# Sample-state matrix memory in two half-size buffers instead of one, in an mLSTM and gated-conv decoder step

## The chip, the cores and the metric

One Trainium2 chip, 8 cores, one launch of the same program on every core with different data. There is no traffic between cores. The metric is the device time in microseconds of the slowest core.

## The reference, cut to what matters

One decoder layer for a prompt (4 sequences of 2048 tokens) and for a decode batch of 128 samples with 4 new tokens each. One head group of the layer is an mLSTM with 4 heads of 256: each sample carries a matrix memory C (4 heads x 256 x 256, float32, 1 MB) and a normaliser n (4 x 256). With b, a, inter, wc, dc from the gates:

```python
    def step(carry, xs):
        C, n, m = carry
        ...
        s = jnp.einsum('bhtd,bhsd->bhts', qq, kk) * dw
        num = jnp.einsum('bhts,bhse->bhte', s, vv) + inter[..., None] * jnp.einsum('bhtd,bhde->bhte', qq, C)
        den = jnp.sum(s, axis=-1) + inter * jnp.einsum('bhtd,bhd->bht', qq, n)
        h = num / jnp.maximum(jnp.abs(den), jnp.exp(-mt))[..., None]
        ...
        C_new = dc[..., None, None] * C + jnp.einsum('bhs,bhsd,bhse->bhde', wc, kk, vv)
        n_new = dc[..., None] * n + jnp.einsum('bhs,bhsd->bhd', wc, kk)
```

So for the samples the kernel must read C and n of each, multiply the sample's queries with them, and write back the decayed C and n plus an outer product of keys and values.

## The kernel before, in words

Each core takes 16 of the 128 samples (64 tokens) and half a prompt sequence (with some work repeated as warm-up). Five passes go over token tiles: two "pre" passes, then "main", "mains" and "main". Only the pass "mains" (the fourth) has the sample tokens. A pass does, in order: layer norm and transposes, gates (line 508), the mLSTM heads (lines 729 to 796), in "mains" the sample-state loop (lines 800 to 836), the gated convolution (line 838), the output projection, the feed-forward up and down projections.

The order on every engine is the order of the program text. The helper class appends each instruction to its engine's list, and ahead of it a wait for every buffer it depends on. One buffer object (a whole tile) is the unit of a dependence: a write to any part of C0f waits for all earlier readers and writers of C0f. A wait is an instruction of its own in the engine's list (emitted at line 205), so an engine that waits does nothing behind the wait. All plain loads and stores are issued by SyncE (SP), from one list of this kind (line 171), so a load that stands behind a store in the text is issued after that store has been issued.

The sample-state loop has 16 iterations, one per sample b, with these steps and lines:

- 804, SP: load of C0f (128 partitions x 4 heads x 2 halves of the key dimension x 256 float32, 1 MB) from DRAM. It needs the last reader of C0f, which is the store of the sample before.
- 805, VectorE (DVE): copy n into the 257th column. 807, ScalarE (ACT): cast of all of C0f to bf16 (C0b, 2056 columns).
- 808, DVE: Qm, the queries with all other samples masked to zero.
- 814, TensorE (PE): 8 matmuls of 257 columns, two for each head, accumulated over all 16 samples in the PSUM buffers PA[0] to PA[3].
- 818 to 823, for each head: DVE makes kwm (masked keys), PE makes two outer products (recorded at line 372, the helper mm) into PA[4] and PA[5], DVE does C0f = decay x C0f + PSUM for both (line 823).
- 826, ACT: copy the 257th column out to n (the tile n0T, which is also the output tile sn_o).
- 827, SP: store of C0f, 1 MB, to DRAM (o_sC).

After the loop the four heads are finished (line 829 and the helper finalize), o_sn and o_sm are stored, and the convolution's weights are loaded from the cache (wb<-wcache, SP) behind them in SP's list.

Of the kernel before, what the change touches and what calls it, by code (L numbers as in the profile page):

```python
# [6 lines left out]
F32 = mybir.dt.float32  # L7
BF16 = mybir.dt.bfloat16
ALU = mybir.AluOpType
# [7 lines left out]
NH = 4  # L17
# [3 lines left out]
TS = 64  # L21
# [7 lines left out]
C_BMREP, C_BM = 896, 1920  # L29
# [215 lines left out]
def build():  # L245
# [13 lines left out]
    C0_d = din("C0", [16, 4, 256, 256]); n0T_d = din("n0T", [128, 128])  # L259
# [20 lines left out]
    with ExitStack() as st:  # L280
        P = Prog(nc, st)
        CON = P.sbuf("con", [128, NCON], F32)
# [14 lines left out]
        n0T = P.sbuf("n0T", [128, 16, 4, 2], F32)  # L297
        sconv_o, sfc_o, sn_o = sconvT, sfcT, n0T
# [3 lines left out]
        dcrs = P.sbuf("dcrs", [128, 4, 16], F32)  # L302
# [4 lines left out]
        xn = P.sbuf("xn", [128, D], BF16)  # L307
        stt = P.sbuf("stt", [128, 4, 6], F32)
        mv = P.sbuf("mv", [128, 4], F32)
        lnst = [P.sbuf("lnst%d" % i, [128, 2, 256], F32) for i in range(2)]  # L310
        etmp = [P.sbuf("etmp%d" % i, [128, 512], F32) for i in range(2)]
        brep = etmp
        qTs = P.sbuf("qTs", [128, 8, TS], BF16)
# [9 lines left out]
        yT = P.sbuf("yT", [128, KC, NTOK], BF16)  # L323
        sT = P.sbuf("sT", [128, KC, 209], BF16, at=yT.off)
        kw = P.sbuf("kw", [128, 1, NTL, 256], BF16)
        vext = P.sbuf("vext", [128, 1, NTL, 257], BF16)
        SwT = P.sbuf("SwT", [128, 128], BF16)
        Bs = P.sbuf("Bs", [128, 257], F32)
        numx = P.sbuf("numx", [128, 257], F32)
        hn = P.sbuf("hn", [128, 256], BF16)  # L330
        cbase = P.cur
        qT = P.sbuf("qT", [128, 2, NTOK], BF16)
        kT = P.sbuf("kT", [128, 2, NTOK], BF16)
        sigo = P.sbuf("sigo", [128, 2, NTOK], BF16)
        Csb = P.sbuf("Csb", [128, 512], F32)
        prod = P.sbuf("prod", [128, 520], F32)
        ctmp = P.sbuf("ctmp", [128, 512], F32)
        psx = P.sbuf("psx", [128, 16, 6], F32)
        cend = P.cur
        P.cur = cbase  # L340
        C0f = P.sbuf("C0f", [128, 4, 2, 257], F32)
        C0b = P.sbuf("C0b", [128, 4, 2, 257], BF16)
        Qm = P.sbuf("Qm", [128, 8, TS], BF16)
        kwm = P.sbuf("kwm", [TS, 256], BF16)
        zend = max(P.cur, cend)
        mixer_bufs = [yT, kw, vext, qT, kT, sigo, SwT, Bs, numx, hn, Csb, prod, ctmp, psx, C0f, C0b, Qm, kwm]
        conv_bufs = [Csb, prod, ctmp, psx]
        samp_bufs = [C0f, C0b, Qm, kwm]
        head_bufs = [qT, kT, sigo]
        P.cur = zbase  # L350
        zT = P.sbuf("zT", [128, JF, NTOK], BF16)
# [6 lines left out]
        PA = [P.psum("pa%d" % i, [128, 512], F32) for i in range(6)]  # L358
# [10 lines left out]
        def mm(ps, out_ap, pairs, reads):  # L369
            n = len(pairs)  # L370
            for i, (l, r) in enumerate(pairs):
                P.op("pe", lambda e, l=l, r=r, i=i: e.matmul(out_ap, lhsT=l, rhs=r, start=(i == 0), stop=(i == n - 1)),  # L372
                     reads=reads, writes=[ps], signal=(i == n - 1))
# [15 lines left out]
        def get_unit(pieces):  # L389
# [7 lines left out]
            else:  # L397
# [19 lines left out]
                                              op0=ALU.add, op1=ALU.mult), reads=[small], writes=[small])  # L417
# [12 lines left out]
             reads=Rt, writes=[sT])  # L430
        load_w(wg, [(0, w_in_r[:, :, 7168:7176])])
        gi_of_group = {0: 0, 1: 1, 3: 2, 4: 3}
        for u in range(24):
# [3 lines left out]
            if g in gi_of_group:  # L437
                gi = gi_of_group[g]
                for cc in range(4):
                    j = sub * 4 + cc  # L440
                    ps = nxt("a", PA)
# [4 lines left out]
                        out=modT[:, gi, j, :], in0=ps[:, 0:17], scalar1=bcol, scalar2=addc, op0=ALU.add, op1=ALU.add),  # L446
                        reads=[ps, small], writes=[modT])
            else:
# [3 lines left out]
                for smp in range(2):  # L452
                    rows = 128 if smp == 0 else TS
                    c0 = 17 if smp == 0 else 145
                    ps = nxt("a", PA)
# [3 lines left out]
                        out=Gb[0:rows, sub * 512:(sub + 1) * 512], in0=ps[0:rows, :], scalar=1.0, in1=br[0:rows, :],  # L459
                        op0=ALU.add, op1=ALU.add), reads=[ps, br], writes=[Gb])  # L460
# [223 lines left out]
        kws = P.sbuf("kws", [TS, 4, 256], BF16)  # L684
        vexts = P.sbuf("vexts", [TS, 4, 257], BF16)
# [6 lines left out]
        for pi, (kind, tok0, nt) in enumerate(passes):  # L692
# [28 lines left out]
            for (ti, rows, col0, smp) in tiles:  # L721
                ps = nxt("a", PA)
                mm(ps, ps[0:rows, 0:8], [(uT[:, k, col0:col0 + rows], wg[:, k, :]) for k in range(KC)], [uT, wg])
                P.op("dve", lambda e, ps=ps, ti=ti, rows=rows: e.tensor_tensor(out=GT[0:rows, ti, :], in0=ps[0:rows, 0:8],
                                                                              in1=small[0:rows, S_BG:S_BG + 8], op=ALU.add),
                     reads=[ps, small], writes=[GT])
                gate_math(ti, rows, smp, masked=(pre or (halo and ti == 0)))
            _ck(P, 'C_' + str(p))
            for h in range(NH):
                wb = get_unit([(0, w_in_r[:, :, 4096 + h * 256:4096 + (h + 1) * 256]), (256, w_in_r[:, :, 5120 + h * 256:5120 + (h + 1) * 256])])  # L730
                for (ti, rows, col0, smp) in tiles:
                    ps = nxt("a", PA)
                    mm(ps, ps[0:rows, :], [(uT[:, k, col0:col0 + rows], wb[:, k, :]) for k in range(KC)], [uT, wb])
                    P.op("dve", lambda e, ps=ps, ti=ti, rows=rows, h=h: e.tensor_scalar(
                        out=kw[0:rows, 0, ti, :], in0=ps[0:rows, 0:256], scalar1=gs["wc"][0:rows, ti, h:h + 1], scalar2=1.0 / 16.0,
                        op0=ALU.mult, op1=ALU.mult), reads=[ps, gs["wc"]], writes=[kw])
                    P.op("act", lambda e, ps=ps, ti=ti, rows=rows: e.copy(out=vext[0:rows, 0, ti, 0:256], in_=ps[0:rows, 256:512]),
                         reads=[ps], writes=[vext])
                if pre:
                    for (ti, rows, col0, smp) in tiles:  # L740
                        for c in range(2):
                            ps_u = nxt("a", PA)
                            mm(ps_u, ps_u[:, 0:257], [(kw[:, 0, ti, c * 128:(c + 1) * 128], vext[:, 0, ti, :])], [kw, vext])
                            P.op("dve", lambda e, ps_u=ps_u, c=c, ti=ti, h=h: e.scalar_tensor_tensor(  # L744
                                out=Cst[:, h, c, :], in0=Cst[:, h, c, :], scalar=gs["dcr"][:, ti, h:h + 1], in1=ps_u[:, 0:257],
# [6 lines left out]
                for cc in range(6):  # L752
                    wsel = wb if cc < 4 else wb2
                    wc0 = (cc % 4) * 128
                    for (b0, bn, smp) in blocks:
                        ps = nxt("a", PA)
# [11 lines left out]
                for (ti, rows, col0, smp) in tiles:  # L768
# [21 lines left out]
                    for c in range(2):  # L790
                        ps_u = nxt("a", PA)
# [8 lines left out]
            if has_s:  # L800
                P.handoff(head_bufs + conv_bufs, samp_bufs)
                accb = [PA[0], PA[1], PA[2], PA[3]]
                for b in range(16):
                    P.dma("sp", C0f[:, :, :, 0:256], C0_d[b].rearrange("h (c q) e -> q h c e", q=128), writes=[C0f])
                    P.op("dve", lambda e, b=b: e.tensor_copy(out=C0f[:, :, :, 256:257], in_=n0T[:, b, :, :].unsqueeze(3)),
                         reads=[n0T], writes=[C0f])
                    P.op("act", lambda e: e.copy(out=C0b[:, :, :, :], in_=C0f[:, :, :, :]), reads=[C0f], writes=[C0b])  # L807
                    P.op("dve", lambda e, b=b: e.tensor_tensor(out=Qm[:, :, :], in0=qTs[:, :, :],
                                                               in1=CON[:, C_BMREP + b * 64:C_BMREP + (b + 1) * 64].unsqueeze(1).to_broadcast([128, 8, TS]),
                                                               op=ALU.mult), reads=[qTs, CON], writes=[Qm])  # L810
                    for h in range(NH):
                        ps = accb[h]
                        for c in range(2):
                            P.op("pe", lambda e, ps=ps, h=h, c=c, b=b: e.matmul(ps[0:TS, 0:257], lhsT=Qm[:, 2 * h + c, :], rhs=C0b[:, h, c, :],  # L814
                                                                               start=(b == 0 and c == 0), stop=(b == 15 and c == 1)),
                                 reads=[Qm, C0b], writes=[ps], signal=(c == 1))
                    for h in range(NH):
                        P.op("dve", lambda e, h=h, b=b: e.tensor_scalar(out=kwm[:, :], in0=kws[:, h, :], scalar1=CON[0:TS, C_BM + b:C_BM + b + 1],
                                                                        scalar2=None, op0=ALU.mult), reads=[kws, CON], writes=[kwm])
                        for c in range(2):  # L820
                            ps_u = PA[4 + c]
                            mm(ps_u, ps_u[:, 0:257], [(kwm[:, c * 128:(c + 1) * 128], vexts[:, h, :])], [kwm, vexts])
                            P.op("dve", lambda e, ps_u=ps_u, c=c, h=h, b=b: e.scalar_tensor_tensor(  # L823
                                out=C0f[:, h, c, :], in0=C0f[:, h, c, :], scalar=dcrs[:, h, b:b + 1], in1=ps_u[:, 0:257],
                                op0=ALU.mult, op1=ALU.add), reads=[C0f, dcrs, ps_u, C0b], writes=[C0f])
                    P.op("act", lambda e, b=b: e.copy(out=sn_o[:, b, :, :], in_=C0f[:, :, :, 256]), reads=[C0f], writes=[sn_o])
                    P.dma("sp", o_sC[b].rearrange("h (c q) e -> q h c e", q=128), C0f[:, :, :, 0:256], reads=[C0f], is_out=True)
                for h in range(NH):
                    P.op("act", lambda e, h=h: e.activation(out=Bs[0:TS, :], in_=accb[h][0:TS, 0:257], func=AF.Copy,
                                                            scale=gs["inter"][0:TS, s_ti, h:h + 1]), reads=[accb[h], gs["inter"]], writes=[Bs])  # L830
                    P.op("dve", lambda e, h=h: e.tensor_tensor(out=numx[0:TS, :], in0=As_sb[:, h, :], in1=Bs[0:TS, :], op=ALU.add),
                         reads=[As_sb, Bs], writes=[numx])
                    finalize(h, s_ti, TS, s_col, gs["en"][0:TS, s_ti, h:h + 1])
                P.dma("sp", o_sn, sn_o[:, :, :, :].rearrange("p a b c -> p (a b c)"), reads=[sn_o], is_out=True)
                P.dma("sp", o_sm, gs["mtok"][0:TS, s_ti, :], reads=[gs["mtok"]], is_out=True)
                P.handoff(samp_bufs, head_bufs + conv_bufs)
# [166 lines left out]
```

How the kernel before makes its waits and increments, by code:

```python
        def run(eng, lst):  # L202
            for o in lst:
                if o[0] == "wait":
                    eng.wait_ge(o[1], o[2])
                else:
                    ins = o[1](eng)
                    if o[2] is not None:
                        ins.then_inc(o[2], o[3])
```

## Time and profile before

| What | us |
|---|---|
| Median of the 2 runs shown | 4751.53 |
| The 2 runs | 4674.65 and 4828.42 |
| The profiled execution, its own time | 4678.15 |
| Its span (slowest of 8 cores, first to last instruction) | 4676.5 |
| Spans of the 8 cores | 4652.4 to 4676.5 |
| Busy in the span: PE, DVE, ACT, POOL | 2443.8, 1318.5, 525.5, 410.7 |

The times of the span are counted from the first instruction of the slowest core (core 3). The profiled execution's own time is 1.65 us more than its span. In the rows below, "busy" is the time in which the engine executed the group, "idle before" is the time in which the engine stood still just ahead of an instruction of the group, and the name behind the arrow is what it stood for. SPq is SP's own queue: the entry lasts while the transfer is issued, not while it runs. A DMA's "us to landing" is from its issue to the arrival of its last completion.

### The profile page before, as it was taken

The numbers are of one execution on the slowest core, as the hardware profiler recorded it, in microseconds if no ns is written. First come the engines' busy times: TensorE is split into PE (matmuls) and PEld (weight loads), VectorE is DVE, ScalarE is ACT, GpSimd is POOL, SyncE is SP. The second block draws the span as 40 slices with busy tenths as digits, with TensorE's granted clock in tenths as the row PEclk, the third lists the DMA queues.
The fourth block names the chain that finished last, engine by engine and source line by source line (L and its number), as shares of the span: only waits on it lengthen the run. The fifth ranks groups of instructions, "written<-read, shape, count | busy, mean of one in ns | idle before, by whom it ended". The sixth has DMA issues, their size and how long they took to land.

```text
span 4676.5 us, 46539 instructions; the slowest of 8 cores (4652.4 to 4676.5 us)
## 1 busy us (share of the span) xinstructions
PE 2443.8 (52%) x15170; PEld 1335.6 (29%) x15170; DVE 1318.5 (28%) x3073; ACT 525.5 (11%) x1185; POOL 410.7 (9%) x695
## 2 busy tenths in 40 slices
PE   0313544653344445445346411274898816675986
PEld 0111322321112222222133200142564313343642
DVE  0002344221142111100432222226552242235422
ACT  0001122110001000000112200100221012102100
POOL 1110000111111111100100000001110010001001
PEclk9956766776676766777667655587999957797998
DMA  9998325897876887799512122341344322352554
GB/s 134 139 157 160 54 82 135 145 193 120 148 142 135 152 155 162 146 195 194 161 55 101 52 90 90 118 163 72 133 175 163 126 95 108 127 208 80 206 192 167
DMA packets 369946, 634.87 MB, mean 136 GB/s; under 512 B 63024, under 2 KB 324784, under 8 KB 326192
## 3 DMA queue, kind: packets, MB, share of 16 engines
q0 software_dynamic: 282512, 169.92, 28.7%
q1 hardware_dynamic: 87200, 461.98, 27.5%
q8 instruction: 129, 2.11, 0.2%
q14 instruction: 105, 0.86, 0.1%
HBM read 644.01 MB, written 157.74 MB: 171 GB/s over the span
## 4 chain that ended last, share of the span: by engine, by line
PE 44%; DMA 26%; DVE 14%; issue 8%; ACT 5%; POOL 2%; DVEq 1%; ACTq 0%; POOLq 0%; SPq 0%
PE pa L372 33%; PE pa L644 8%; DMA wb<-w_ada 6%; DMA wb<-w_up 5%; DMA wb<-w_down 3%; DMA wb<-w_in 3%; DMA wcache<-wb 2%; DMA C0f<-C 2%; ACT uT L492 2%; DVE stt L464 2%; DMA wb<-wcache 2%; DVE uT L488 2%; POOL wb L171 1%; DMA o_sC<-C0f 1%; DVE C0f L823 1%
## 5 line engine op out<-in xcount | busy, mean ns | idle before, releaser
L372 PE MATMUL pa<-uT,wb 128*128 128x384 bf16 (+1 forms) x8704 | 1229.4, 307 | 479.6 <-DMA wb<-w_up 301.0
L372 PEld LDWEIGHTS pa<-uT,wb 128*128 128x128 bf16 x8704 | 731.0, 101 | 978.5 <-issue 598.3
L644 PE MATMUL pa<-wb,zT 128*128 128x512 bf16 (+1 forms) x1760 | 417.9, 401 | 133.6 <-DMA wb<-w_down 104.3
L644 PEld LDWEIGHTS pa<-wb,zT 128*128 128x128 bf16 (+1 forms) x1760 | 179.1, 103 | 371.8 <-issue 194.2
L481 PE MATMUL pt<-identb,xn 128*128 128x128 bf16 (+1 forms) x432 | 51.3, 302 | 413.4 <-DVE xn L474 411.9
L372 PE MATMUL pa<-wb,uT 128*128 128x512 bf16 (+1 forms) x1088 | 263.1, 406 | 1.6 <-DVE Cst L744 1.5
L651 DVE TENSOR_TENSOR etmp<-pa,G 128x512 f32<-128x512 f32 x80 | 55.3, 691 | 648.9 <-PE pa L644 648.9
L644 PE MATMUL pa<-wb,yT 128*128 128x512 bf16 (+1 forms) x640 | 151.8, 401 | 71.6 <-DMA wb<-w_out 44.8
L481 PEld LDWEIGHTS pt<-identb,xn 128*128 128x128 bf16 (+1 forms) x432 | 41.2, 139 | 424.9 <-issue 424.9
L372 PE MATMUL pa<-sT,wb 128*128 128x17 bf16 x1024 | 29.6, 175 | 243.5 <-DMA wb<-w_ada 181.2
L372 PEld LDWEIGHTS pa<-wb,uT 128*128 128x128 bf16 (+1 forms) x1088 | 112.6, 105 | 146.8 <-issue 37.9
L814 PE MATMUL pa<-C0b,Qm 128*64 128x257 bf16 x128 | 30.4, 418 | 216.9 <-ACT C0b L807 216.9
L665 POOL TENSOR_TENSOR R<-R,uTf 128x2048 f32<-128x2048 f32 (+1 forms) x20 | 90.0, 4498 | 600.2 <-DVE R L663 596.6
L464 DVE BATCH_NORM_STATS2 stt<-R 128x6 f32<-128x512 f32 (+1 forms) x188 | 129.9, 691 | 41.2 <-DMA R<-xp 26.6
L895 DVE TENSOR_SCALAR abuf<-abuf,small 128x128 f32<-128x128 f32 x44 | 12.7, 288 | 433.9 <-ACT abuf L893 433.9
L893 ACT COPY abuf<-pa 128x384 f32<-128x384 f32 x132 | 63.3, 480 | 567.9 <-PE pa L372 567.9
L624 PE MATMUL pt<-identb,hn 128*128 128x128 bf16 (+1 forms) x80 | 14.4, 282 | 196.5 <-DVE hn L620 196.5
L171 POOL DMA_DIRECT2D wb<-w_in x80 | 76.6, 975 | 436.2 <-PE pa L372 387.0
L492 ACT ACTIVATE uT<-pt,modT 128x128 bf16<-128x128 bf16 x200 | 91.4, 457 | 188.5 <-DVE uT L488 171.0
L468 ACT ACT_TABLE_LOAD x6 | 7.7, 1283 | 926.8 <-DVE mv L466 926.8
L644 PEld LDWEIGHTS pa<-wb,yT 128*128 128x128 bf16 (+1 forms) x640 | 65.2, 103 | 157.6 <-issue 92.8
L372 PE MATMUL pa<-wb,sT 128*128 128x512 bf16 (+1 forms) x256 | 66.0, 419 | 77.3 <-DMA wb<-w_ada 76.2
(167 smaller groups left out, 2193.5 us busy)
## 6 DMA issues: line engine op xcount, KB each, us to landing
wb<-wcache SPq DMA_DIRECT2D x240, 1024.0 KB, 7.1
wcache<-wb SPq DMA_DIRECT2D x62, 2048.0 KB, 8.4
wb<-w_ada POOLq DMA_DIRECT2D x48, 1024.0 KB, 20.8
wb<-w_up POOLq DMA_DIRECT2D x88, 512.0 KB, 9.3
wb<-w_in POOLq DMA_DIRECT2D x80, 512.0 KB, 14.0
R<-xp SPq DMA_DIRECT2D x16, 1024.0 KB, 13.4
wb<-w_down POOLq DMA_DIRECT2D x16, 1024.0 KB, 23.2
C0f<-C SPq DMA_DIRECT2D x16, 1024.0 KB, 5.5
```

Source lines behind the costliest of these rows:

```text
L171: self.ops[e].append(("op", lambda eng: eng.dma_start(out=out_ap, in_=in_ap), dsem, 16))
L372: P.op("pe", lambda e, l=l, r=r, i=i: e.matmul(out_ap, lhsT=l, rhs=r, start=(i == 0), stop=(i == n - 1)), reads=reads, writes=[ps], signal ...
L464: P.op("dve", lambda e, q=q: e.bn_stats(out=stt[0:rows, q, :], in_=src_buf[0:rows, ti, q * 512:(q + 1) * 512]), reads=[Rt[ti]], writes=[stt])
L481: P.op("pe", lambda e, k=k, kk=kk, pt=pt: e.transpose(out=pt[:, kk, 0:rows], in_=xn[0:rows, k * 128:(k + 1) * 128], identity=identb[0:rows ...
L488: P.op("dve", lambda e, k=k, kk=kk, pt=pt: e.tensor_scalar(out=uT[:, k, col0:col0 + rows], in0=pt[:, kk, 0:rows], scalar1=modT[:, gsc, k, ...
L492: P.op("act", lambda e, k=k, kk=kk, pt=pt: e.activation(out=uT[:, k, col0:col0 + rows], in_=pt[:, kk, 0:rows], func=AF.Identity, bias=modT ...
L644: P.op("pe", lambda e, ps=ps, k=k, k0=k0, wb=wb, rows=rows, col0=col0: e.matmul(ps[0:rows, :], lhsT=lhs_buf[:, k, col0:col0 + rows], rhs=w ...
L651: P.op("dve", lambda e, ps=ps, rows=rows, Gb=Gb, et=et, nb=nb: e.tensor_tensor(out=et[0:rows, :], in0=ps[0:rows, :], in1=Gb[0:rows, nb * 5 ...
L665: P.op("pool", lambda e: e.tensor_tensor(out=R[0:rows, ti, :], in0=R[0:rows, ti, :], in1=uTf[0:rows, 1, :], op=ALU.add), reads=[Rt[ti], uT ...
L814: P.op("pe", lambda e, ps=ps, h=h, c=c, b=b: e.matmul(ps[0:TS, 0:257], lhsT=Qm[:, 2 * h + c, :], rhs=C0b[:, h, c, :], start=(b == 0 and c ...
L823: P.op("dve", lambda e, ps_u=ps_u, c=c, h=h, b=b: e.scalar_tensor_tensor(out=C0f[:, h, c, :], in0=C0f[:, h, c, :], scalar=dcrs[:, h, b:b + ...
L893: P.op("act", lambda e, pa=pa, bn=bn: e.copy(out=abuf[:, 2:2 + bn], in_=pa[:, 0:bn]), reads=[pa], writes=[abuf])
```

## The change

The tile C0f becomes two tiles C0fH of half the size (two heads each, 0.5 MB), and likewise C0b; Qm gets two copies, taken by b % 2, and kwm two, taken by the head's number within its half. The unused tiles lnst (4096 bytes a partition) are dropped, which moves the tiles allocated after them. In the loop, Qm is made first; then an inner loop over hf = 0, 1 goes through all other steps for two heads: load, copy of n, cast, matmuls, kwm and update, copy out of n, store.

```diff
-        lnst = [P.sbuf("lnst%d" % i, [128, 2, 256], F32) for i in range(2)]
...
-        C0f = P.sbuf("C0f", [128, 4, 2, 257], F32)
-        C0b = P.sbuf("C0b", [128, 4, 2, 257], BF16)
-        Qm = P.sbuf("Qm", [128, 8, TS], BF16)
-        kwm = P.sbuf("kwm", [TS, 256], BF16)
+        C0fH = [P.sbuf("C0f%d" % i, [128, 2, 2, 257], F32) for i in range(2)]
+        C0bH = [P.sbuf("C0b%d" % i, [128, 2, 2, 257], BF16) for i in range(2)]
+        QmR = [P.sbuf("Qm%d" % i, [128, 8, TS], BF16) for i in range(2)]
+        kwmR = [P.sbuf("kwm%d" % i, [TS, 256], BF16) for i in range(2)]
...
                 for b in range(16):
...
+                    Qm = QmR[b % 2]
+                    P.op("dve", lambda e, b=b, Qm=Qm: e.tensor_tensor(out=Qm[:, :, :], in0=qTs[:, :, :],
...
+                    for hf in range(2):
+                        Cf, Cb = C0fH[hf], C0bH[hf]
+                        P.dma("sp", Cf[:, :, :, 0:256], C0_d[b, 2 * hf:2 * hf + 2].rearrange("h (c q) e -> q h c e", q=128), writes=[Cf])
+                        P.op("dve", lambda e, b=b, hf=hf, Cf=Cf: e.tensor_copy(out=Cf[:, :, :, 256:257], in_=n0T[:, b, 2 * hf:2 * hf + 2, :].unsqueeze(3)),
+                             reads=[n0T], writes=[Cf])
+                        P.op("act", lambda e, Cf=Cf, Cb=Cb: e.copy(out=Cb[:, :, :, :], in_=Cf[:, :, :, :]), reads=[Cf], writes=[Cb])
+                        for hl in range(2):
+                            h = 2 * hf + hl
+                            ps = accb[h]
+                            for c in range(2):
+                                P.op("pe", lambda e, ps=ps, h=h, hl=hl, c=c, b=b, Qm=Qm, Cb=Cb: e.matmul(
+                                    ps[0:TS, 0:257], lhsT=Qm[:, 2 * h + c, :], rhs=Cb[:, hl, c, :],
...
+                        for hl in range(2):
+                            h = 2 * hf + hl
+                            kwm = kwmR[hl]
...
+                            for c in range(2):
+                                ps_u = PA[4 + c]
+                                mm(ps_u, ps_u[:, 0:257], [(kwm[:, c * 128:(c + 1) * 128], vexts[:, h, :])], [kwm, vexts])
+                                P.op("dve", lambda e, ps_u=ps_u, c=c, h=h, hl=hl, b=b, Cf=Cf: e.scalar_tensor_tensor(
...
+                        P.op("act", lambda e, b=b, hf=hf, Cf=Cf: e.copy(out=sn_o[:, b, 2 * hf:2 * hf + 2, :], in_=Cf[:, :, :, 256]), reads=[Cf], writes=[sn_o])
+                        P.dma("sp", o_sC[b, 2 * hf:2 * hf + 2].rearrange("h (c q) e -> q h c e", q=128), Cf[:, :, :, 0:256], reads=[Cf], is_out=True)
```

## Rows read from the trace of the kernel before

**Rows 1.** The whole span by line, from the chain that ended last (the page).

```profile
PE pa L372 33%; PE pa L644 8%; DMA wb<-w_ada 6%; DMA wb<-w_up 5%; DMA wb<-w_down 3%; DMA wb<-w_in 3%; DMA wcache<-wb 2%; DMA C0f<-C 2%; ACT uT L492 2%; DVE stt L464 2%; DMA wb<-wcache 2%; DVE uT L488 2%; POOL wb L171 1%; DMA o_sC<-C0f 1%; DVE C0f L823 1%
```

**Rows 2.** Stretches: the sample stage, one store, one load, one sample's compute.

```profile
core 3: us, PE busy (x) PEld busy (x) DVE busy (x) ACT busy (x) POOL busy (x), PEclk, DMA share, GB/s
2656.80:3013.50 356.70, 67.20 (x256) 31.53 (x256) 86.15 (x224) 34.02 (x34) 0.00 (x0) 0.50 0.28 91
...
2764.84:2769.30 4.46, 0.00 (x0) 0.00 (x0) 0.00 (x0) 0.20 (x1) 0.00 (x0) 0.50 0.67 235
2769.37:2774.90 5.53, 0.00 (x0) 0.00 (x0) 0.00 (x0) 0.00 (x0) 0.00 (x0) 0.50 0.61 190
2774.90:2787.34 12.44, 4.20 (x16) 1.97 (x16) 5.38 (x14) 1.91 (x1) 0.00 (x0) 0.50 0.00 0
```

**Rows 3.** SP's own waits in the sample stage.

```profile
SPq L205 <- DVE C0f L823: 280.8, 16, 18.1
SPq L205 <- DMA o_sC<-C0f: 60.8, 15, 4.6
```

**Rows 4.** The chain that ended last, through one sample (start, us, what).

```profile
2764.84 4.45 DMA o_sC<-C0f
2769.37 5.51 DMA C0f<-C
...
2775.51 1.91 ACT C0b L807
...
2777.55 1.90 PE pa L814 x8
...
2779.96 0.49 DVE C0f L823
...
2786.13 0.49 DVE C0f L823
...
2787.34 4.45 DMA o_sC<-C0f
```

**Rows 5.** The same chain ahead of another cast: first and last of six waits.

```profile
2752.61 0.04 issue
...
2752.89 0.04 issue
```

**Rows 6.** Two casts of different widths on ACT, grouped by shape.

```profile
L807 ACT CAST C0b<-C0f 128x2056 bf16<-128x2056 f32 x16 | 30.5, 1905 | 161.3 <-DVE C0f L805 161.3
...
L796 ACT CAST Cbf<-Cst 128x514 bf16<-128x514 f32 x36 | 22.3, 620 | 132.8 <-DVE Cst L793 117.7 <-DVE SwT L772 15.0
```

**Rows 7.** One head's kwm against the update ahead of it (timeline).

```profile
2784.73 0.48 DVE L823 SCALAR_TENSOR_TENSOR C0f<-C0f,dcrs,pa 128x257 f32<-128x257 f32 x1 [0.17 <-DVE C0f L823]
2785.13 0.27 DVE L818 TENSOR_SCALAR kwm<-kws,con 64x256 bf16<-64x256 bf16 x1
```

**Rows 8.** Stretches inside one store (first row) and inside the load behind it.

```profile
2765.70:2768.90 3.20, 0.00 (x0) 0.00 (x0) 0.00 (x0) 0.00 (x0) 0.00 (x0) 0.50 0.94 327
2769.37:2770.60 1.23, 0.00 (x0) 0.00 (x0) 0.00 (x0) 0.00 (x0) 0.00 (x0) 0.50 0.04 15
2770.60:2772.65 2.05, 0.00 (x0) 0.00 (x0) 0.00 (x0) 0.00 (x0) 0.00 (x0) 0.50 0.90 248
2772.65:2774.10 1.45, 0.00 (x0) 0.00 (x0) 0.00 (x0) 0.00 (x0) 0.00 (x0) 0.50 1.00 352
```

**Rows 9.** Two stores issued in a row by SP at the loop's end (timeline).

```profile
3013.41 0.38 SPq L171 DMA_DIRECT2D o_sC<-C0f  x1
3013.88 0.53 SPq L171 DMA_DIRECT2D o_sn<-n0T  x1
```

**Rows 10.** Issues at 2291.43 us: a load right behind a 1 MB store.

```profile
R<-xp SPq DMA_DIRECT2D x1, 1024.0 KB, 8.5
```

**Rows 11.** SP's issues around it (timeline).

```profile
2291.05 0.34 SPq L171 DMA_DIRECT2D y_p<-R  x1
2291.43 1.40 SPq L171 DMA_DIRECT2D R<-xp  x2
```

More of the change, by code:

```diff
@@ L340, in build @@
         P.cur = cbase
-        C0f = P.sbuf("C0f", [128, 4, 2, 257], F32)
-        C0b = P.sbuf("C0b", [128, 4, 2, 257], BF16)
-        Qm = P.sbuf("Qm", [128, 8, TS], BF16)
-        kwm = P.sbuf("kwm", [TS, 256], BF16)
+        C0fH = [P.sbuf("C0f%d" % i, [128, 2, 2, 257], F32) for i in range(2)]
+        C0bH = [P.sbuf("C0b%d" % i, [128, 2, 2, 257], BF16) for i in range(2)]
+        QmR = [P.sbuf("Qm%d" % i, [128, 8, TS], BF16) for i in range(2)]
+        kwmR = [P.sbuf("kwm%d" % i, [TS, 256], BF16) for i in range(2)]
         zend = max(P.cur, cend)
-        mixer_bufs = [yT, kw, vext, qT, kT, sigo, SwT, Bs, numx, hn, Csb, prod, ctmp, psx, C0f, C0b, Qm, kwm]
+        mixer_bufs = [yT, kw, vext, qT, kT, sigo, SwT, Bs, numx, hn, Csb, prod, ctmp, psx] + C0fH + C0bH + QmR + kwmR
         conv_bufs = [Csb, prod, ctmp, psx]
-        samp_bufs = [C0f, C0b, Qm, kwm]
+        samp_bufs = C0fH + C0bH + QmR + kwmR
         head_bufs = [qT, kT, sigo]
@@ L803, in build @@
                 for b in range(16):
[L804 to L825, printed above, removed]
@@ L826, in build @@
-                    P.op("act", lambda e, b=b: e.copy(out=sn_o[:, b, :, :], in_=C0f[:, :, :, 256]), reads=[C0f], writes=[sn_o])
-                    P.dma("sp", o_sC[b].rearrange("h (c q) e -> q h c e", q=128), C0f[:, :, :, 0:256], reads=[C0f], is_out=True)
+                    Qm = QmR[b % 2]
+                    P.op("dve", lambda e, b=b, Qm=Qm: e.tensor_tensor(out=Qm[:, :, :], in0=qTs[:, :, :],
+                                                                      in1=CON[:, C_BMREP + b * 64:C_BMREP + (b + 1) * 64].unsqueeze(1).to_broadcast([128, 8, TS]),
+                                                                      op=ALU.mult), reads=[qTs, CON], writes=[Qm])
@@ new lines, in build @@
+                    for hf in range(2):
[10 more added lines that the diff above has]
+                                    ps[0:TS, 0:257], lhsT=Qm[:, 2 * h + c, :], rhs=Cb[:, hl, c, :],
+                                    start=(b == 0 and c == 0), stop=(b == 15 and c == 1)),
+                                    reads=[Qm, Cb], writes=[ps], signal=(c == 1))
+                        for hl in range(2):
+                            h = 2 * hf + hl
+                            kwm = kwmR[hl]
+                            P.op("dve", lambda e, h=h, b=b, kwm=kwm: e.tensor_scalar(out=kwm[:, :], in0=kws[:, h, :], scalar1=CON[0:TS, C_BM + b:C_BM + b + 1],
+                                                                                    scalar2=None, op0=ALU.mult), reads=[kws, CON], writes=[kwm])
+                            for c in range(2):
+                                ps_u = PA[4 + c]
+                                mm(ps_u, ps_u[:, 0:257], [(kwm[:, c * 128:(c + 1) * 128], vexts[:, h, :])], [kwm, vexts])
+                                P.op("dve", lambda e, ps_u=ps_u, c=c, h=h, hl=hl, b=b, Cf=Cf: e.scalar_tensor_tensor(
+                                    out=Cf[:, hl, c, :], in0=Cf[:, hl, c, :], scalar=dcrs[:, h, b:b + 1], in1=ps_u[:, 0:257],
+                                    op0=ALU.mult, op1=ALU.add), reads=[Cf, dcrs, ps_u, Cb], writes=[Cf])
+                        P.op("act", lambda e, b=b, hf=hf, Cf=Cf: e.copy(out=sn_o[:, b, 2 * hf:2 * hf + 2, :], in_=Cf[:, :, :, 256]), reads=[Cf], writes=[sn_o])
+                        P.dma("sp", o_sC[b, 2 * hf:2 * hf + 2].rearrange("h (c q) e -> q h c e", q=128), Cf[:, :, :, 0:256], reads=[Cf], is_out=True)
```

## The prediction

> **What bounds the kernel now.** I first read the chain of work that ended last, over the whole span [rows 1]: it is mostly matmuls and weight transfers; the loop that the change touches has C0f's load (2%), o_sC's store (1%) and the update at line 823 (1%). So the reader should expect a small stake. The stretches [rows 2] say how small: the sample stage lasts 356.7 us of 4676.5 (7.6%), and in it every engine is mostly idle (DVE 86 us busy, PE 67, ACT 34, DMA share 0.28). It is a chain of latencies, not a load on any engine. The chain through one sample [rows 4] has three parts, one after the other: store, 2764.84 to the load's issue at 2769.37; load, landed at 2769.37 + 5.51 = 2774.88; compute, until the next store's issue at 2787.34. That is 10.04 us of DMA (store issue to load landing) and 12.46 us of compute. The same three rows of stretches show DMA at 0.67 and 0.61 with no engine at work, then engines at work with DMA at 0.00 [rows 2]: nothing overlaps. Check of the model: one first load of 5.51, 16 computes of 12.46 and 15 exposures of 10.04 make 355.5 us, against 356.7 measured. To win over 2% of 4678.15 (94 us) the change must take 5.9 us from each of 16 samples.
>
> **Can a load run beside compute?** This decides the case. SP's own waits [rows 3] name what SP stands for: 280.8 us in 16 waits for the update at line 823, that is, for the data of the store, and 60.8 us in 15 waits for the store to land, ahead of the next load. The change removes the second kind: the load of one half goes into another tile than the store just issued reads. It doesn't remove the first. In the text the order is load 0, compute 0, store 0, load 1, compute 1, store 1; SP's list has store 0 ahead of load 1, and the wait for update 0 is ahead of both. So load 1 isn't issued while half 0 is computed, although its tile is free; it is issued just behind store 0. Each half is then a new serial step: load, compute, store's issue. What overlaps is a store with the load behind it, and nothing else. The number of exposed loads doubles from 16 to 32.
>
> **Compute of one half.** From the chain [rows 4], landing to issue of the store, with two heads for four:
> - Landing to cast's start: 2775.51 - 2774.88 = 0.63. It holds the copy of n and a row of waits on ACT, six pieces 0.055 us apart [rows 5]; four of them are for the four heads' matmuls that read C0b, and two of those go: 0.52.
> - The cast. 2056 columns take 1.905 us and 514 take 0.620 [rows 6], so 0.000833 us a column and 0.19 fixed; 1028 columns give 1.05. With 0.14 from its end to the first matmul (2777.55), 1.19.
> - First matmul to first update: 2779.96 - 2777.55 = 2.41 with 8 matmuls in 1.90, 0.2375 each. Four go: 1.46.
> - From head to head 2.06 (from the first head's 2779.96 to the fourth's 2786.13, a third of it). One such step for two heads: 2.06. The second kwm tile doesn't shorten it: kwm of the next head starts 0.40 us after the second update's start [rows 7], right behind it in DVE's list, so it waits for DVE's order and not for its tile. PSUM for the products is still two buffers.
> - Last head's first update to the store's issue: 2787.34 - 2786.13 = 1.21.
>
> Sum 6.44, for a sample 12.88 against 12.46: the split costs 0.42 us a sample, since waits, the fixed part of the cast and the way from first matmul to update are paid twice. Qm made before the loads and its second copy save nothing on the path: before, Qm ran on DVE under the 1.9 us cast; now it runs under the load. If that cover were gone it would be 0.7 us of DVE a sample. The added copies (lines 805 and 826 for each half) are in the sum or run on ACT beside the transfers. Dropping lnst touches no instruction, and the pass after the loop begins from the last update as before: 0.
>
> **Exposure between two halves** (store's issue to the next load's landing; 31 of them, and one first load). No row shows a 0.5 MB store with a 0.5 MB load behind it, so it is bounded from both sides. SP needs 0.47 us from one issue to the next [rows 9]. A load alone [rows 8]: 15, 248 and 352 GB/s times 1.23, 2.05 and 1.45 us is 1 MB; the first two give 0.53 MB, so half the bytes are there 3.28 us after issue, and the landing comes 0.78 us after the last byte: 4.06.
> - Low: the store ahead costs the load nothing, 0.47 + 4.06 = 4.53.
> - High: the load is put back by the whole transfer of the half store (3.2 us for 1 MB [rows 8], so 1.6): 6.13.
> - Nearest row: a 1 MB load issued at 2291.43 right behind a 1 MB store issued at 2291.05 landed 8.5 us after its issue [rows 10, 11], 8.88 after the store's. A load alone took 5.51, so the store did put it back by 3.0. Of the 8.88 some 1.7 don't scale (0.9 from the store's issue to its first bytes, 0.78 at the end); half of the rest is 3.6. Together 5.3.
>
> I take 5.3, since it is the one row of this very pair; twice that is 10.6 against 10.04 before. So the exposed transfers don't shrink: the store's landing is gone, but a second load's start and end are paid.
>
> On this point the Trainium skill, in DMA: Bandwidth & Descriptors (Anatomy of one DMA), gives a DMA some 2.0 us fixed and bytes at 436 GB/s. The store agrees (4.45 against 4.4), the load doesn't (5.51). By that estimate a half load would land after 3.2 us, the exposure would be 3.7, and the stage would be some 31 us shorter. The same page (Queues, rings and completion order) says that an engine of the queue takes descriptors in ring order, by which the load would wait for the store's bytes as in the pair above. The two pull in opposite directions, and the measured pair stands with the second.
>
> **Sum.** After: 4.06 + 32 x 6.44 + 31 x 5.3 = 4.06 + 206.1 + 164.3 = 374.5. Before by the same model 355.5. Difference +19.0 us: +6.7 from compute, +13.7 from the exposures (31 x 5.3 against 15 x 10.04), -1.4 from the first load. 4678.15 + 19 = 4697 us, 0.4% above the profiled execution. The median of the two runs shown is 4751.53; it is the middle of 4674.65 and 4828.42, and the profiled execution stands with the lower one, so the sum is made against that level. About 2% is what a measurement of this kernel can tell from no change, so I forecast no difference that can be told.
>
> **Rivals.**
> - *The store hides behind the load's start.* Loads show 1.23 us without bytes and a slow first part [rows 8]; if this runs under the store's 1.6 us, the exposure is 4.53 and the stage 4.06 + 206.1 + 140.4 = 350.6: -5 us, 4673. The balance is at (355.5 - 210.2) / 31 = 4.69. For it: the slow start is latency and not bytes. Against it: the pair [rows 10].
> - *Slower: small transfers don't get cheaper.* The place is the load behind a store on SP's queue; if store and load disturb each other, the half-size pair costs near the full one. At 6.13 the stage is 400.2, +45 us, 4723. At the full pair's 8.88 it is 485.4, +130 us, 4808. It is slower by over 2% from an exposure of (355.5 + 94 - 210.2) / 31 = 7.7. For it: 32 exposed loads for 16, and 3.0 us of delay in the pair. Against it: the store's 0.86 us ahead of its bytes is short, and bytes make up most of both times [rows 8].
> - *True prefetch.* If load 1 ran under compute 0, no transfer would be exposed and the stage would be 4.1 + 206 us and a last bit: -145 us, 4533, 3% faster. The DMA is free in compute [rows 2]. Against it: SP's 280.8 us of waits [rows 3] stand in its list ahead of that load. It would need an order that the diff doesn't have.
>
> **How the numbers follow.** My case (exposure 4.8 to 5.9, 4682 to 4716) 0.63; hidden start 0.24; slower mechanism 0.10, of which 0.03 beyond 2%; prefetch 0.03. Bounds 4673 and 4723, and 0.3% (14 us) on either side for one execution against another (the cores' own spans lie 24 us apart) give 4659 to 4737. Faster by over 2%: 0.03. Slower by over 2%: 0.03. Within: 0.94.
>
> **What would show it.** Right: in the changed profile SP waits some 30 times for the update at the line of the scalar_tensor_tensor, about 6.4 us of compute each, and almost never for o_sC; each load is issued 0.4 to 0.5 us behind a store; the DMA share in compute stays 0.00; the cast is 1.05 us; from store issue to load landing 5.3 us; a sample's period 23.5 us against 22.5. Wrong: a load in flight beside an update, an exposure under 4.5 or over 6.1, or a head step other than 2.06. The convolution's first matmuls should come 19 us later relative to the stage's start.

## The result, and the profile after

| | before | changed |
|---|---|---|
| Median of all runs, us (42 and 43 runs) | 4692.76 | 4711.17 |
| Lowest, us | 4671.57 | 4690.59 |
| Ratio of changed to before | | 1.0033, 95% interval 1.0017 to 1.0048 |
| Profiled execution, us | 4678.15 | 4688.92 |
| Sample stage, us (first load's issue to last store's issue, mean of 8 cores) | 356.1 | 374.3 |

The change makes the kernel 0.33% slower, some 15 us, and the interval doesn't reach 1. The medians hold some disturbed runs of both kernels; the ratio leaves them out. The sample stage alone grew by 18.2 us, so the whole difference is there. What comes after it didn't change: from the last store's issue to the end of the span it is 1654.6 us before and 1655.3 after (mean of 8 cores).

The chain by line of the changed kernel (the page). Lines above the loop are one lower than before; in the loop the load's copy of n is now 810, the cast 812, the query matmuls 817, kwm 824, the update 829, the copy out of n 832.

```profile
PE pa L371 32%; PE pa L643 8%; DMA wb<-w_ada 6%; DMA wb<-w_up 6%; DMA wb<-w_down 3%; DMA C0f<-C 3%; DMA wb<-w_in 3%; DMA wb<-wcache 2%; ACT uT L491 2%; DVE stt L463 2%; POOL wb L171 2%; DVE uT L487 2%; DMA wcache<-wb 1%; DVE C0f L829 1%; DMA wb<-w_out 1%
```

Against [rows 1], the load of C0f went from 2% to 3%, and the store o_sC is gone from the list. That is the whole change in one line: the store is hidden, the loads are exposed more often.

The stretches, with the columns of [rows 2]: the stage on the slowest core, and the compute of one half.

```profile
2655.00:3027.20 372.20, 69.29 (x256) 27.57 (x256) 88.59 (x240) 40.13 (x65) 0.00 (x0) 0.50 0.29 89
2774.55:2780.92 6.37, 2.16 (x8) 0.86 (x8) 2.47 (x7) 1.05 (x1) 0.00 (x0) 0.50 0.00 0
```

In the second, DMA is at 0.00 as it was in [rows 2]: no load runs beside compute. SP's own waits in the stage:

```profile
SPq L205 <- DVE C0f L829: 341.0, 32, 12.6
SPq L205 <- ACT sigs L778: 45.8, 1, 45.8
```

The 60.8 us for o_sC of [rows 3] are gone; the wait for the update is still there, 32 times for 16. (The 45.8 us are one wait ahead of the first load, and the kernel before has it too.) The chain through one half (start, us, what), to be laid beside [rows 4]:

```profile
2757.99 0.38 SPq L171
...
2758.52 4.47 DMA C0f<-C
...
2763.45 1.06 ACT C0b L812
2764.51 0.14 issue
2764.65 1.04 PE pa L817 x4
...
2766.19 0.49 DVE C0f L829
...
2768.24 0.49 DVE C0f L829
...
2769.45 0.38 SPq L171
```

Landing at 2758.52 + 4.47 = 2762.99, next store's issue at 2769.45: 6.46 us of compute. The SPq pieces are stores being issued; of the store, only its issue is now in the chain. The transfers of that half's successor, in stretches (core 7, columns of [rows 2]): store issued at 2769.45, load issued at 2769.98.

```profile
2769.45:2770.40 0.95, 0.00 (x0) 0.00 (x0) 0.53 (x1) 0.20 (x1) 0.00 (x0) 0.50 0.04 13
2770.40:2771.40 1.00, 0.00 (x0) 0.00 (x0) 0.00 (x0) 0.00 (x0) 0.00 (x0) 0.50 0.98 325
2771.40:2772.40 1.00, 0.00 (x0) 0.00 (x0) 0.00 (x0) 0.00 (x0) 0.00 (x0) 0.50 0.92 210
2772.40:2773.40 1.00, 0.00 (x0) 0.00 (x0) 0.00 (x0) 0.00 (x0) 0.00 (x0) 0.50 0.92 309
2773.40:2774.50 1.10, 0.00 (x0) 0.00 (x0) 0.00 (x0) 0.00 (x0) 0.00 (x0) 0.50 0.50 175
```

The store's bytes come first. The dip to 210 GB/s falls where the store ends and the load begins; I read it as the load's slow start, which before stood alone with 15 and then 248 GB/s [rows 8]. The DMA issues of the stage (KB each, median us to landing):

```profile
C0f<-C SPq DMA_DIRECT2D x32, 512.0 KB, 4.5
o_sC<-C0f SPq DMA_DIRECT2D x32, 512.0 KB, 3.2
```

### The profile page after: what moved, and what is told of

The parts are those of the page before. It is cut to its first block, busy times and chain, and to the rows that moved or that the text cites. A ratio compares the mean times of both kernels' runs of the same rounds, so it can differ in the third digit from the quotient of the medians.

```text
span 4687.4 us, 46764 instructions; the slowest of 8 cores (4665.2 to 4687.4 us)
## 1 busy us (share of the span) xinstructions
PE 2433.2 (52%) x15170; PEld 1327.6 (28%) x15170; DVE 1320.6 (28%) x3089; ACT 534.2 (11%) x1217; POOL 411.5 (9%) x695
## 4 chain that ended last, share of the span: by engine, by line
PE 43%; DMA 27%; DVE 14%; issue 8%; ACT 5%; POOL 2%; DVEq 1%; SPq 0%; POOLq 0%; ACTq 0%
PE pa L371 32%; PE pa L643 8%; DMA wb<-w_ada 6%; DMA wb<-w_up 6%; DMA wb<-w_down 3%; DMA C0f<-C 3%; DMA wb<-w_in 3%; DMA wb<-wcache 2%; ACT uT L491 2%; DVE stt L463 2%; POOL wb L171 2%; DVE uT L487 2%; DMA wcache<-wb 1%; DVE C0f L829 1%; DMA wb<-w_out 1%
## 6 DMA issues: line engine op xcount, KB each, us to landing
R<-xp SPq DMA_DIRECT2D x16, 1024.0 KB, 12.8
wb<-w_down POOLq DMA_DIRECT2D x16, 1024.0 KB, 23.9
```

## The experiments

The theory: SP's list order puts the wait for a half's update ahead of the other half's load, so the second tile gives no prefetch; it only hides the store, and the split pays a second load and a second set of fixed steps. The table has the stage as defined above, mean of 8 cores.

| Run | Stage, us | Against before |
|---|---|---|
| before | 356.1 | |
| changed | 374.3 | +18.2 |
| e1, load moved in the text | 224.8 | -131.3 |
| e2, stores issued by ACT | 226.7 | -129.4 |
| e3, both halves in one tile | 432.2 | +76.1 |
| e4, two full tiles, no split | 335.9 | -20.2 |
| e5, one Qm, one kwm | 373.0 | +16.9 |
| e7, both kwm first | 350.4 | -5.7 |
| e9, loads issued by ACT | 363.1 | +7.0 |
| e10, staggered, three tiles | 250.6 | -105.5 |
| e8, three tiles, both kwm first | 200.0 | -156.1 |
| e11, staggered, four tiles | 137.4 | -218.7 |

**e1: the load moved.** Only one DMA's place differs from the changed kernel.

```diff
+                def load(k):
+                    P.dma("sp", C0fH[k % 2][:, :, :, 0:256], C0_d[k // 2, 2 * (k % 2):2 * (k % 2) + 2].rearrange("h (c q) e -> q h c e", q=128),
+                          writes=[C0fH[k % 2]])
+                for k in range(2):
+                    load(k)
                 for b in range(16):
...
-                        P.dma("sp", Cf[:, :, :, 0:256], C0_d[b, 2 * hf:2 * hf + 2]...
...
                         P.dma("sp", o_sC[b, 2 * hf:2 * hf + 2]...
+                        if 2 * b + hf + 2 < 32:
+                            load(2 * b + hf + 2)
```

> The changed kernel with one DMA moved in SP's list: the load of a half is issued right behind the store of the same tile one sample earlier, so ahead of the other half's store (the first two loads ahead of the loop). Theory (SP's list order keeps the load from running beside compute): a tile's cycle is load 3.7 to 4.1, compute 6.46, store 3.2 to 3.7, so 13.6 to 14.2 us a sample against 23.4; the stage goes from 372 to some 220 to 230 us, the whole is 3% faster than before (about 4545 us). Rival (a load can't run beside compute, or engines and transfers slow each other): the stage stays above 300 us.

Measured: 4540.86 us median, ratio to before 0.9675 (0.9631 to 0.972), stage 224.8 us. SP's waits:

```profile
SPq L205 <- DVE C0f L835: 113.0, 32, 10.3
SPq L205 <- DMA o_sC<-C0f: 87.3, 30, 5.1
```

The wait for the update fell from 341.0 to 113.0 us, and the wait for the store's landing is back (87.3 us), now on a tile that is used while the other computes. So SP's list order kept the load from running beside compute: that is shown. A sample costs 224.8 / 16 = 14.05 us, within the theory's band, but not for the theory's reason. Two stores and the copy of n between them (timeline), and DVE's waits for a load in the stage:

```profile
2741.71 0.38 SPq L171 DMA_DIRECT2D o_sC<-C0f  x1
2742.15 0.17 DVE L816 COPY C0f<-n0T 128x4 f32<-128x4 f32 x1 [0.51 <-ACT n0T L838]
...
2748.51 0.38 SPq L171 DMA_DIRECT2D o_sC<-C0f  x1
```

```profile
DVE C0f L816 <- DMA C0f<-C: 13.1, 13, 4.2
```

The stores follow each other after 6.81 us (the median on each of the 8 cores): 6.46 of compute and 0.35 more, because the copy of n stands behind ACT's copy out of n, which writes the same tile n0T. In most halves the load has landed by then, and DVE waits for loads 2 to 13 us by core in the whole stage. So it is compute that paces the loop. The tile's own cycle of store, load and compute (3.2 + 3.9 + 6.46 = 13.6 us) just about fits into two such halves (13.6), and that the theory's number came out is luck.

**e2: the same by another queue.** The text's order stays; the store leaves SP's list.

```diff
-                        P.dma("sp", o_sC[b, 2 * hf:2 * hf + 2]...
+                        P.dma("act", o_sC[b, 2 * hf:2 * hf + 2]...
```

> The changed kernel with only the stores of the halves issued by ACT in place of SP; the text's order is kept. Theory: what holds the loads back is the store's wait ahead of them in SP's list, so this must do the same as moving the load: stage 220 to 235 us (ACT pays some 0.1 to 0.4 us a half for the issue). Rival (the gain needs another order of the loads): the stage stays near 372 us.

Measured: 4541.64 us in the profiled execution, stage 226.7, stores again 6.81 us apart (median). With the store gone from SP's list, the load needs no other place. The two edits have only the store's position relative to the load in common, so that is the cause.

**e3: the second tile taken away.**

```diff
-                        Cf, Cb = C0fH[hf], C0bH[hf]
+                        Cf, Cb = C0fH[0], C0bH[0]
```

> The changed kernel with both halves in the same tile (C0fH[0], C0bH[0]), so that a load waits for the store ahead of it to land again. Theory: the split alone, with nothing overlapped, costs 32 exposures of 3.2 + 0.1 + 3.7 to 4.1 = 7.0 to 7.4 us; stage 3.7 + 206.7 + 31 x 7.2 = some 425 to 440 us, 55 to 65 above the changed kernel, so hiding the store's landing is worth that and the split itself costs 70 to 80 against before. Rival (the second tile buys nothing, the half store is as good as free): within 15 us of 372.

Measured: 4745.3 us in the profiled execution, stage 432.2, as expected. (The edit also leaves one C0b tile; the steps that use it stand one after the other in any case.) Its chain between two halves:

```profile
2755.54 3.10 DMA o_sC<-C0f
2758.68 0.04 issue
2758.72 4.28 DMA C0f<-C
```

So the change is two parts of opposite sign: the split without the overlap costs 76 us, the overlap of store and load gives 58 of them back.

**e4: the overlap without the split.** The kernel before, with two full tiles (C0f2[b % 2]).

```diff
-        C0f = P.sbuf("C0f", [128, 4, 2, 257], F32)
+        C0f2 = [P.sbuf("C0f%d" % i, [128, 4, 2, 257], F32) for i in range(2)]
...
+                    C0f = C0f2[b % 2]
```

> The kernel before with two full-size C0f tiles taken in turn, nothing split: only the store's landing is taken off the load. Theory (store and load share one queue and its bytes are paid in order): exposure 0.5 + 8.4 = 8.9 us against 10.04, as in the pair y_p, R of the trace before; stage 5.5 + 16 x 12.46 + 15 x 8.9 = 338 us, 18 less than before. Rival (the load's start hides the store): exposure 0.5 + 5.5 = 6.0, stage 295 us.

Measured: stage 335.9 us, 20 less than before, against 338 of the theory and 295 of the rival. The load lands late, as the pair did in [rows 10]:

```profile
2763.32 0.38 SPq L171
...
2763.86 8.33 DMA C0f<-C
```

From the store's issue to the landing 8.87 us here, 8.3 to 9.1 by core; [rows 10, 11] gave 8.88. The whole kernel's time stayed unclear: 4677.66 us in the profiled execution, and no interval. That is the slowest core; the mean of the 8 cores' spans fell from 4663.4 to 4637.8 us.

**e5: the second Qm and kwm taken away.**

```diff
-                    Qm = QmR[b % 2]
+                    Qm = QmR[0]
...
-                            kwm = kwmR[hl]
+                            kwm = kwmR[0]
```

> The changed kernel with one Qm and one kwm tile instead of two each. Theory (DVE's order, not the tile, paces kwm, and Qm has free time under the load): nothing changes, stage 372 us within 3 us and 2.06 us from head to head. Rival (the second copies carry part of the result): the stage grows by 10 us or more.

Measured: 4694.9 us in the profiled execution, stage 373.0 (374.3 with the copies; the cores of one run differ by up to 10 us here). The copies are worth nothing in this order.

**e7: both kwm ahead of the first update.** Needs the second kwm tile.

```diff
                         for hl in range(2):
                             h = 2 * hf + hl
                             kwm = kwmR[hl]
                             P.op("dve", ... kwm ...)
+                        for hl in range(2):
+                            h = 2 * hf + hl
+                            kwm = kwmR[hl]
                             for c in range(2):
```

> The changed kernel with both heads' kwm made before the first update of the half, in place of each ahead of its own products. Theory (kwm behind the update in DVE's list sets the 2.06 us from head to head): the step falls to some 1.3 us, two updates back to back, so 32 x 0.75 = 24 us less, stage some 348 us. Rival (PSUM tiles or PE set the step): unchanged at 372.

Measured: 4660.61 us (one run), stage 350.4, 23.9 less than the changed kernel. From its timeline, an update of the first head and the first of the second:

```profile
2775.83 0.48 DVE L832 SCALAR_TENSOR_TENSOR C0f<-C0f,dcrs,pa 128x257 f32<-128x257 f32 x1 [2.56 <-PE pa L371]
...
2777.14 0.48 DVE L832 SCALAR_TENSOR_TENSOR C0f<-C0f,dcrs,pa 128x257 f32<-128x257 f32 x1 [0.17 <-DVE C0f L832]
```

1.31 us from head to head against 2.06: DVE's order and not a tile or PSUM set the old step.

**e9: does the load wait in one queue, or for the engines?**

```diff
-                        P.dma("sp", Cf[:, :, :, 0:256], C0_d[b, 2 * hf:2 * hf + 2]...
+                        P.dma("act", Cf[:, :, :, 0:256], C0_d[b, 2 * hf:2 * hf + 2]...
```

> The changed kernel with the loads of the halves issued by ACT, the stores by SP as before; the load stands behind the copy of n in ACT's list, so it is issued at the same point as now (0.3 us behind the store). If the load is put back because it stands behind the store in one queue's order: exposure 0.35 + 3.7 to 4.1 = 4.0 to 4.5 us against 5.2, stage 335 to 350 us. If it is because both use the same DMA engines, whatever the queue: exposure 4.9 to 5.3, stage 365 to 375.

Measured: 4683.8 us in the profiled execution, stage 363.1, between the two bands and 2 us below that of shared engines. The exposure tells more. Its issues (timeline) and landings (DMA view):

```profile
2768.99 0.37 SPq L171 DMA_DIRECT2D o_sC<-C0f  x1
2769.07 0.20 ACT L832 COPY n0T<-C0f 128x4 f32<-128x4 f32 x1 [5.02 <-DVE C0f L829]
2769.14 0.38 ACTq L171 DMA_DIRECT2D C0f<-C  x1
```

```profile
C0f<-C ACTq DMA_DIRECT2D x32, 512.0 KB, 4.6
o_sC<-C0f SPq DMA_DIRECT2D x32, 512.0 KB, 4.1
```

The load is issued 0.15 us behind the store instead of 0.53, and from its own issue it takes as long as in the changed kernel (4.6 to 4.8 against 4.5 to 4.8 by core). (363.1 - 3.9 - 32 x 6.46) / 31 = 4.9 us of exposure against 5.3: what was won is the issue gap. With two queues the store pays too (4.1 us for 3.2). So the order within one queue isn't needed to put the load back: the two transfers hold each other up on queues of their own as well. That the DMA engines are what they share, and not something behind them, is argued and not shown.

**e10: staggered, three tiles.** Loads as in e1 with three tiles, and the loop in parts: part_a is kwm, copy of n, cast; part_b the products, updates, copy out of n and store; part_m the query matmuls.

```diff
+                part_a(0)
+                for k in range(32):
+                    if k + 1 < 32:
+                        part_a(k + 1)
+                    part_b(k)
+                    part_m(k)
+                    if k + 2 < 32:
+                        load(k + 2)
```

> Built on what the earlier runs showed, for a version that beats both: three half tiles with the load of two halves ahead issued behind each store, and the steps of a half staggered: kwm, copy of n and cast of half k+1 are ahead of the products and updates of half k, the query matmuls of k behind them; four kwm tiles. Theory (the stage is a chain of latencies that the order makes): a half is then bound by its updates (2 x 1.3) and the copies beside them, 3.3 to 3.8 us, or by the transfers, 1 MB in 3.0 to 3.3 us; stage 110 to 130 us, the whole 5% faster than before, some 4450 us. Rival (transfers in both directions at once slow down, or PE at its low clock binds): above 160 us.

Measured: 4589.34 us median, ratio 0.9774 (0.9691 to 0.9857), stage 250.6: faster than before, but far over the theory's 110 to 130 us, and slower than e1. The timeline shows why:

```profile
2767.54 0.40 SPq L171 DMA_DIRECT2D C0f<-C  x1
2772.26 0.17 DVE L822 COPY C0f<-n0T 128x4 f32<-128x4 f32 x1 [4.34 <-DMA C0f<-C]
2772.36 0.48 DVE L847 SCALAR_TENSOR_TENSOR C0f<-C0f,dcrs,pa 128x257 f32<-128x257 f32 x1
```

The copy of n for half k+1 stands ahead of half k's updates and waits for a load issued only 4.7 us before. It is the mistake of the change itself, made on DVE: something that must wait, ahead of work that needn't. The rival named for this run (transfers or PE) gave the right side, above 160 us, but wasn't the cause; e11 shows that.

**e8: three tiles, unstaggered.** e1 with three tiles (C0fH[k % 3]) and e7's order of kwm.

> Three half tiles, the load of two halves ahead issued behind each store, both kwm first, the other steps in the changed kernel's order (not staggered). Theory (the load moved in e1 still waited for its tile's store to land, 87 us of SP's waits; a third tile takes that away): every transfer is hidden and a half costs its compute alone, 6.46 - 0.75 = 5.7 us; stage 4 + 32 x 5.7 = 187 us, the whole some 4505 us (ratio 0.96). Rival (transfers in both directions beside compute cost more): 200 us or more.

Measured: 4519.87 us median, ratio 0.9669 (0.9627 to 0.9711), stage 200.0, 13 over the theory and just where the rival begins. A store follows the last after 6.06 us, not 5.7: the 5.7 was counted from a load's landing to the store's issue, and from there the copy of n waits 0.44 us more, for ACT's copy out of n (it is the same tile, n0T).

```profile
2739.93 0.38 SPq L171 DMA_DIRECT2D o_sC<-C0f  x1
2740.01 0.20 ACT L841 COPY n0T<-C0f 128x4 f32<-128x4 f32 x1 [4.62 <-DVE C0f L838]
2740.37 0.17 DVE L816 COPY C0f<-n0T 128x4 f32<-128x4 f32 x1 [0.51 <-ACT n0T L841]
...
2745.99 0.38 SPq L171 DMA_DIRECT2D o_sC<-C0f  x1
```

The rival (transfers cost more) isn't the cause, since DVE waits for a load only once in the stage, on this core:

```profile
DVE C0f L816 <- DMA C0f<-C: 3.5, 1, 3.5
```

The 6.06 us are e1's 6.81 less the 0.75 of e7's order, so the third tile by itself made the halves no shorter. The theory took SP's 87 us of waits in e1 for a cost, and by DVE's waits they cost next to nothing. What the third tile may do is keep the shorter halves free of the tile's cycle (an estimate for two tiles: 3.2 + 3.9 + 5.7 = 12.8 us against 2 x 6.06); no run has two tiles with both kwm first.

**e11: staggered, four tiles, loads three halves ahead.**

```diff
-                for k in range(2):
+                for k in range(3):
                     load(k)
...
-                    if k + 2 < 32:
-                        load(k + 2)
+                    if k + 3 < 32:
+                        load(k + 3)
```

> The staggered version with four half tiles and loads three halves ahead. In e10 the copy of n for half k+1 stands in DVE's list ahead of the updates of half k and waits there for a load that was issued only behind the store of half k-1, so a half cost the exposure (5.1) plus the updates (2.7). Theory: with the load one half earlier that wait is gone, and a half costs DVE's own work (four updates in 2.6, copies and masks 1.0) or 1 MB of transfers (3.0 to 3.6), whichever is more: 3.6 to 4.0 us, stage 120 to 135 us, the whole some 4445 us (ratio 0.95). Rival (it was not the wait on the load): the stage stays near 250 us.

Measured: 4461.13 us median, ratio 0.954 (0.9499 to 0.9582), stage 137.4. It beats both kernels. The stage and one half of it (columns of [rows 2]), and DVE's waits for a load in 120 us of it (total, times, longest):

```profile
2655.00:2785.00 130.00, 69.05 (x241) 26.02 (x241) 83.00 (x231) 39.17 (x62) 0.00 (x0) 0.50 0.82 245
2699.99:2703.98 3.99, 2.28 (x8) 0.86 (x8) 3.02 (x8) 1.25 (x2) 0.00 (x0) 0.50 0.86 247
```

```profile
DVE C0f L822 <- DMA C0f<-C: 25.6, 26, 2.1
```

The wait on the load was the cause in e10: with the load one half earlier the stage fell by 113 us. It is smaller now, but not gone, and the stage is just over the band. In most halves the load still lands last: a load is issued 0.6 us behind a store and lands 5.1 us later (means), from there it is 2.7 us over the copy of n and the four updates to the issue of a store, and these 8.4 us span two halves, so 4.2 a half, against 4.15 measured from store to store. DMA share is 0.82 for 0.28 in [rows 2], so the transfers are near a limit of their own too: the load took 5.1 us for 4.7 in e10. What would bind with the load earlier still, no run tells.

## Why the prediction was right, and where it wasn't

Right: the mechanism and its size. The sum said that the stage would go from 355.5 to 374.5 us; it went from 356.1 to 374.3. It said +19 us, or 1.0041; the ratio is 1.0033 (1.0017 to 1.0048). Point by point:

- *No load beside compute.* DMA at 0.00 in compute, 341.0 us of SP's waits for the update; and e1 and e2, which each take the store away from ahead of the load, win 150 us against the changed kernel. Shown.
- *Compute of a half, 6.44.* Measured 6.46: landing to cast 0.46 (0.52 forecast), cast and the gap 1.20 (1.19), to the first update 1.54 (1.46), head step 2.05 (2.06), to the store's issue 1.21. The cast took 1049 ns as interpolated between two widths:

```profile
L812 ACT CAST C0b<-C0f 128x1028 bf16<-128x1028 f32 x32 | 33.6, 1049 | 170.7 <-DVE kwm L824 161.8 <-DVE C0f L810 9.0
```

- *Exposure, 5.3.* (374.3 - 3.9 - 32 x 6.46) / 31 = 5.28. The low bound (4.53) would have been the rival in which the store hides; the high one (6.13) didn't come either. Inside it, small errors cancel: the gap between the issues is 0.53 for 0.47, and a half load alone takes 3.9 for 4.06. The store puts the load back by some 0.8 us (4.7 for 3.9 alone, the medians by core of the changed kernel and of e3), as the forecast implied (5.3 - 4.53), and by less than its 1.6 us of transfer, since the load's slow start runs under it. Some luck is in the 5.3: the row of the pair [rows 10] had a second load issued behind it (the x2 in [rows 11]), and so wasn't clean; e4's clean pair gave 8.6 on the mean of 8 cores, near enough to 8.88.
- *Qm, kwm, lnst: nothing.* e5 for the first two. That the move of the other tiles costs nothing was not tested by a run. After the stage nothing changed (1654.6 and 1655.3 us to the end), and the stage's growth is that of the sum.

Wrong: the step "About 2% is what a measurement of this kernel can tell from no change, so I forecast no difference that can be told". The sum in the same text said 0.4% slower, and 43 runs against 42 told it from none: the interval, 1.0017 to 1.0048, is 0.3% wide, so the 2% was too coarse by far. The forecast should have been what the sum said, slower by a little; the chance of "slower by over 2%" is another question than the sign. Connected with it is the level: 4697 us was built on the profiled execution (4678.15) and so stood 1.1% below the 4751.53 shown as median before, which reads as a gain where the kernel got slower. That median was the middle of two runs 154 us apart and no level of this kernel: 42 runs gave 4692.76. The changed kernel's 4711.17 is 14 us over 4697, as 4692.76 is 14.6 over 4678.15; the difference was right and the base low by 0.3%.

The rival of true prefetch was priced at -145 us for an order that the diff doesn't have. Built in e1 it gave -131 in the stage. The price left out the 0.35 us in each half by which the copy of n waits for ACT's copy out of n (32 times, 11 us), and the few waits for loads that are left.

## What to carry to other kernels

Two buffers give no overlap while the load of one stands behind the store of the other in the list of an engine that waits in order: look at what the issuing queue waits for, and where in its list that wait is. Move the load ahead of the wait, or the store to another queue, and count how far ahead of its first consumer a load is really issued; the consumer's own list (here DVE's copy of n in e10) can bring the stall back. A transfer split in two pays its start and end twice: here 0.5 MB took 3.9 us and 1 MB 5.4.

## What the runs showed of the hardware that I had not expected

- A load behind a store of equal size is put back by half of the store's transfer at 0.5 MB (0.8 of 1.6 us: the changed kernel against e3), and by most of it at 1 MB (8.0 against 5.4 alone, so 2.6 of 3.2 us: e4, means). An estimate from [rows 8] gives both nearly: the store's bytes end 0.9 + 1.6 or 0.9 + 3.2 us behind its issue, and a load's bytes would begin 0.5 + 1.2 us behind it, so 0.8 and 2.4 us. In e4 the store landed late as well (5.5 us for 4.5); why is open.
- On two queues instead of one the load takes as long from its issue (4.6 us) and wins only the gap between the issues, and the store lands later (4.1 for 3.2): e9.
- With transfers in both directions nearly all the time the core moved 247 GB/s at a DMA share of 0.86 (e11), where a lone store moved 327 and a lone load up to 352 [rows 8]. The Trainium skill, in DMA: Bandwidth & Descriptors (Anatomy of one DMA), has 2.0 us plus bytes at 436 GB/s, fitted to DMAs that GpSimd issues. Carried over to SP's DMAs it is an estimate, which the prediction didn't say: for a half of 0.5 MB it gives 3.2 us, which the stores agree with (2.9 to 3.3 by core in e3 and the changed kernel) and the loads, at 3.9 alone, don't. By it the exposure would have been 3.7 us; it was 5.3.
